# Laying a weight stream's units beside each other in memory, in sections of one, two, four and twelve

### What is the reference?

```python
def reference(x, c, w_ada, ..., w_in, ..., cmp_w1_k, ..., cmp_w1_v, ..., w_out, rel_bias):
    mod = silu(c) @ w_ada + b_ada                     # 2048 x 6144
    shift, scale, gate = split(mod, 3)
    h = rms_norm(x, pre_norm) * (1 + scale) + shift   # 512 tokens x 2048
    proj = h @ w_in                                   # short conv, FoX and NSA inputs, their gates
    y_a = short_conv(...)                             # gated convolution heads
    y_f = forgetting_attention(...)                   # 6 heads of 128
    y_n = native_sparse_attention(...)                # 6 heads; compress (cmp_w1), select, window
    y = concat(y_a * silu(z_a), y_f * silu(z_f), y_n * silu(z_n)) @ w_out
    return x + gate * rms_norm(y, post_norm)
```

### What was edited?

The units, their order, their sizes, their slots in `w_raw` and every wait stay. What changes is where the rows of a unit lie in `stream`. The 295 units are taken in sections of twelve (`SECTION`), and the sections take turns (`BESIDE`): in the first, the units stay one behind the other; in the second, the rows of two units lie beside each other, so that row p of the second unit follows row p of the first; in the third those of four; in the fourth those of all twelve; then again from one. A unit's DMA then reads 128 rows of the same length as before, but from row to row it goes on by the width of the whole stripe (`pitch`): for units of 1024 words 4 KB, 8 KB, 16 KB or 48 KB. The host packs the array accordingly.

```diff
-UNIT_AT = [sum(n for _, _, n in LOADS[:u]) for u in range(NL)]
+SECTION, BESIDE = 12, (1, 2, 4, 12)
+
+
+def stripes():
+
+    at, base, u = [], 0, 0
+    while u < NL:
+        n = min(BESIDE[u // SECTION % len(BESIDE)], NL - u)
+        widths = [w for _, _, w in LOADS[u:u + n]]
+        at += [(base, sum(widths), sum(widths[:i])) for i in range(n)]
+        base, u = base + P * sum(widths), u + n
+    return at
+
+
+STRIPE = stripes()
...
-                src = stream[P * UNIT_AT[u]:P * (UNIT_AT[u] + n)].rearrange("(p n) -> p n", p=P)
+                base, pitch, col = STRIPE[u]
+                src = stream[base:base + P * pitch].rearrange("(p n) -> p n", p=P)[:, col:col + n]
                 sp.dma_start(w_raw[:, u % NRAW, 0:n], src).then_inc(raw_in[u % NRAW], 16)
...
-    return np.concatenate(blocks)
+    rows, u = [], 0
+    while u < NL:
+        n = sum(base == STRIPE[u][0] for base, _, _ in STRIPE)
+        rows.append(np.concatenate(blocks[u:u + n], axis=1).reshape(-1))
+        u += n
+    return np.concatenate(rows)
```

More of the change, by code:

```diff
@@ L1629, in weight_stream @@
             n, half = where
-            blocks.append(ada[half * HALF:(half + 1) * HALF, n * P:(n + 1) * P].T.reshape(-1))
+            blocks.append(ada[half * HALF:(half + 1) * HALF, n * P:(n + 1) * P].T)
             continue
@@ L1641, in weight_stream @@
             c0 = K_F + (2 * p + hh) * P
-            blocks.append(inw[8 * half:8 * half + 8, :, c0:c0 + P].transpose(2, 0, 1).reshape(-1))
+            blocks.append(inw[8 * half:8 * half + 8, :, c0:c0 + P].transpose(2, 0, 1).reshape(P, -1))
             continue
@@ L1653, in weight_stream @@
             block = np.concatenate([inw[k:k + step, :, c0:c0 + w] for c0, w in parts], axis=2)
-        blocks.append(np.ascontiguousarray(block.transpose(1, 0, 2)).reshape(-1))
-    return np.concatenate(blocks)
+        blocks.append(np.ascontiguousarray(block.transpose(1, 0, 2)).reshape(P, -1))
+    rows, u = [], 0
[4 more added lines that the diff above has]
+    return np.concatenate(rows)
 def column_inputs(c, pre_norm, b_ada, conv_w, post_norm, pe_k, pe_v):
```

### Where does the old version spend its time?

How to read it: one execution, slowest core, us unless ns; L and a number is a source line. 1 busy time by engine, 2 the same in 40 slices (tenths; PEclk the granted TensorE clock), 3 DMA queues, 4 the chain that set the end, 5 groups by cost and what they waited for, 6 DMA issues and landing times.

```text
span 501.0 us, 5921 instructions; the slowest of 8 cores (495.4 to 501.0 us)
## 1 busy us (share of the span) xinstructions
PE 450.7 (90%) x2252; PEld 301.0 (60%) x2252; DVE 285.3 (57%) x459; ACT 157.7 (31%) x267; POOL 1.4 (0%) x5
## 2 busy tenths in 40 slices
PE   1868989997997899999898999999998999999984
PEld 0556867876775688565576546787644554556531
DVE  2997798867888876224122555766875444343202
ACT  3654235433534431221011232455531213022002
POOL 0000000000000000000000000000000000000000
PEclk9988999998999899999989899999999999999998
DMA  8999999999999968999999999999799999999993
GB/s 216 322 323 327 316 330 316 290 310 309 309 313 337 319 227 246 290 338 325 323 310 307 337 289 323 328 295 269 221 311 332 341 309 333 327 331 314 291 295 127
DMA packets 46023, 151.26 MB, mean 302 GB/s; under 512 B 5365, under 2 KB 6405, under 8 KB 45484
## 3 DMA queue, kind: packets, MB, share of 16 engines
q1 hardware_dynamic: 45628, 149.56, 93.6%
q10 hardware_dynamic: 336, 1.32, 1.0%
q0 software_dynamic: 32, 0.01, 0.0%
HBM read 150.33 MB, written 0.55 MB: 301 GB/s over the span
## 4 chain that ended last, share of the span: by engine, by line
PE 60%; DMA 21%; DVE 10%; ACT 3%; issue 3%; SPq 2%; DVEq 0%; ACTq 0%
DMA w_raw<-stream 19%; PE bank L780 9%; PE bank L643 7%; PE bank L645 7%; PE bank L644 7%; DVE w_raw L1281 4%; PE bank L801 4%; PE bank L749 3%; PE bank L862 2%; PE bank L864 2%; PE bank L863 2%; PE bank L688 2%; PE bank L791 2%; PE bank L691 2%; DMA rel<-rel_bias 2%
## 5 line engine op out<-in xcount | busy, mean ns | idle before, releaser
L1018 ACT ACTIVATE w_hi<-w_raw 128x512 fp32r<-128x512 f32 (+6 forms) x71 | 58.0, 826 | 139.2 <-DMA w_raw<-stream 120.4
L1221 DVE TENSOR_TENSOR w_lo<-w_raw,w_hi 128x512 fp32r<-128x512 f32 (+6 forms) x71 | 66.0, 939 | 22.5 <-ACT w_hi L1018 21.8
L780 PE MATMUL bank<-w_raw,xo_mix 128*64 128x512 f32 (+2 forms) x288 | 72.0, 564 | 1.8 <-ACT staged L1142 1.8
L688 PE MATMUL bank<-h_hi,w_hi 128*128 128x512 f32 x112 | 33.9, 448 | 18.9 <-ACT h_hi L1075 18.8
L643 PE MATMUL bank<-w_hi,h_hi 128*128 128x512 f32 (+1 forms) x128 | 46.0, 360 | 3.6 <-DVE w_lo L1221 3.6
L645 PE MATMUL bank<-w_hi,h_lo 128*128 128x512 f32 (+1 forms) x128 | 43.7, 341 | 0.0
L644 PE MATMUL bank<-w_lo,h_hi 128*128 128x512 f32 (+1 forms) x128 | 43.7, 341 | 0.0
L1281 DVE CUSTOM_DVE_ANT_0 w_raw<-w_raw,c_bc,cols 128x2048 f32<-128x2048 f32 x16 | 37.6, 2351 | 10.4 <-DMA w_raw<-stream 10.4
L780 PEld LDWEIGHTS bank<-w_raw,xo_mix 128*64 128x64 f32 x288 | 22.0, 138 | 30.5 <-issue 27.2
L1281 DVE CUSTOM_DVE_ANT_0 w_raw<-w_raw,c_bc,b 128x2048 f32<-128x2048 f32 x16 | 38.5, 2406 | 3.2 <-DMA w_raw<-stream 3.2
L688 PEld LDWEIGHTS bank<-h_hi,w_hi 128*128 128x128 f32 x112 | 22.1, 207 | 28.4 <-ACT h_hi L1075 20.2
(11 more groups left out here) (214 smaller groups left out, 633.0 us busy)
## 6 DMA issues: line engine op xcount, KB each, us to landing
w_raw<-stream SPq DMA_DIRECT2D x233, 512.0 KB, 10.8
w_raw<-stream SPq DMA_DIRECT2D x18, 448.0 KB, 12.4
w_raw<-stream SPq DMA_DIRECT2D x18, 256.0 KB, 10.3
x_sb<-x SPq DMA_DIRECT2D x3, 1024.0 KB, 12.7
w_raw<-stream SPq DMA_DIRECT2D x7, 320.0 KB, 11.3
w_raw<-stream SPq DMA_DIRECT2D x8, 274.0 KB, 9.5
w_raw<-stream SPq DMA_DIRECT2D x8, 262.0 KB, 8.2
x_sb<-x ACTq DMA_DIRECT2D x1, 1024.0 KB, 9.1
```

The costliest lines, as they stand in the source:

```text
L688: pe.matmul(bank[m][:, :], hi[:, cs[m]], h_hi[:, k, :], start=k == 0, stop=False)
L780: mm = pe.matmul(dst[rows, 0:n], xo_mix[:, k, 0:OWN], raw(w)[:, ws], start=k < 2, stop=k >= KT - 2)
L1018: act.activation(split(w)[0], raw(w), ACT.Copy).then_inc(hi_done, 1)
L1221: dve.tensor_tensor(lo, raw(w), hi.bitcast(F32), ALU.subtract).then_inc(lo_done, 1)
```

### How long did it take before?

| what | value |
|---|---|
| time, median of 3 runs | 506.16 us (505.87 to 507.6) |
| the profiled execution's own time | 502.9 us |
| its span on the slowest core (3) | 501.0 us; the eight cores 495.4 to 501.0 us |
| TensorE (PE) busy | 450.7 us, 90% |
| VectorE (DVE) busy | 285.3 us, 57% |
| ScalarE (ACT) busy | 157.7 us, 31% |
| moved by DMA | 151.26 MB, mean 302 GB/s |
| mean granted TensorE clock | 0.976 to 0.986 of full speed |

### What was predicted before the run?

The prediction took the weight stream to bound the kernel, with TensorE close behind. Transfers, waits and instructions at 0 each summed to 0, so it expected 506.6 us, with 503.5 to 513.0 us as the range.

### Did it help?

The edit cost 1.5% of the run time.

| | before | after |
|---|---|---|
| median of 6 runs each, same chip | 506.63 us (504.38 to 508.54) | 515.95 us (512.91 to 531.04) |
| ratio after / before, 95% interval | | 1.0154 (1.0115 to 1.0194) |
| span of the slowest core in the profiled execution | 501.0 us | 513.7 us |

The kernel became slower by 1.54%; of 506.63 us that is 7.8 us. The ratio leaves disturbed runs out, which is why it is less than that of the two medians, 1.018.

What follows compares the result with a forecast made beforehand.

Steps and rivals of the forecast that it cites:

- What bounds the kernel: Whole kernel: bound by its weight stream, TensorE close behind; DMA engines busy 99, 95 and 96% from 30 to 480 us.
- Number and size of the packets: Stream's queue: 45628 packets with 149.56 MB, 3.28 KB each, should stay as they are with rows further apart.
- The sum of zero: Whole kernel: transfers 0, waits 0, instructions 0, sum 0, leaving the spread between builds, about half a microsecond.
- the term of the transfers: Stream's queue: 0, if each packet still takes 0.164 us.
- priced at 1% as an illustration: Sections with two, four and twelve units beside each other: packets longer by 1% would add 3.5 us.
- The conversion: Stream's queue: longer packets lengthen its 469 us busy time in proportion to the affected share, nearly all on the path.
- slower case: Rows 48 KB apart, a quarter of the units, collide in memory, take 8% longer: 9.4 us more; slower by over 0.3%: 0.35.

### Why was the prediction wrong?

**The main cause.** Transfers of units whose rows of 4 KB lie 8 KB apart, and less so those with four or twelve units beside each other, are served more slowly, packet by packet; it is the step of 8 KB and not distance as such that costs. (What happens inside the memory no run shows.) With every full unit's rows 8 KB apart and nothing between them the kernel was 5.9% slower (ratio 1.0589) and a 4 KB packet took 210.5 ns; with the rows 12 KB apart instead the loss was 0.3% (1.0031) and the packet took 195.0 ns. With all units in pairs it was 2.9%, and with 4 KB of padding after each pair of full rows 0.5%. The step isn't the whole account: with the 8 KB step everywhere and nothing between the rows, packets took 218.4 and 215.4 ns in the two stretches up to 330 us but 201.1 after, where 12 KB gave 197.4; and with twelve beside each other a step of 44 KB cost as much as one of 48 KB (201.2 and 202.5 ns). In the changed kernel the 4 KB packets of the pair sections rose from 202.7 to 216.3 ns, those of four and twelve from 200.2 and 199.2 to 203.4 and 203.2 ns.

**What bounds the kernel: right.** The prediction said that the stream sets the time and that a slower transfer has almost nowhere to hide. The stream's packets took 439.8 us per DMA engine before and 448.1 us after, 8.3 us more; the time rose by 0.0154 x 506.63 = 7.8 us, so little of it was hidden.

**Number and size of the packets: right.** 45628 packets and 149.56 MB before and after.

**The sum of zero: the failed step.** From packets equal in number and size the prediction concluded that the term of the transfers is zero, and gave 506.6 us with 513.0 us as its upper end; the median was 515.95 us. That a packet's duration may depend on where its neighbours lie was named as the thing that the rows can't show, and then priced at 1% as an illustration. Over all full units it rose by 2.5% (199.5 to 204.5 ns). The conversion itself held: by it, a packet time longer by 448.1 / 439.8, 1.9% over all sizes, on the 469 us that the queue was busy, would have been 8.9 us, against 7.8 us measured. The range should have covered 2 or 3% at a DMA share of 0.95 to 0.99.

**Which layout would be the worst: wrong.** The prediction's slower case put 8% on the sections with rows 48 KB apart, on the thought that more distance means more trouble, and its 515.5 us (9.4 us on the 506.16 us measured first) is close to the measured time by the wrong route. Those packets rose by 2.0%; the pairs, with the smallest step, by 6.7%. With the pairs alone in place the loss was 1.00%, with four and twelve alone 0.79%, and with twelve everywhere 1.62%, less than the 2.88% of pairs everywhere. That the time of the slower case came near is luck.

**Padding, and how near the stream is to what memory gives.** The Trainium skill's page DMA: Bandwidth & Descriptors, under Latency and other measured facts, tells of copies of 128 rows between tensors in device memory, which fell to about half their rate at row pitches of some MB and came back with 4 KB of padding; it advises to pad the pitch by a few KiB or to lay tiles out contiguously, and calls the aliasing of memory channels behind it an inference. The runs here agree with its remedy at a pitch of 8 KB (2.9% without the padding, 0.5% with it), where the loss is far smaller. The Trainium skill's page HBM Reference, under Specifications (TRN2), has two cores share one memory domain, with about 358 GB/s each. The profile before has a mean of 302 GB/s with slices of up to 341 GB/s on its slowest core, so the stream runs not far below that share. That this is why a layout which memory serves a little less evenly can be felt is argued, not measured: no run here left a core out.

**What a neighbour does.** With every unit in a pair the kernel lost half of what it lost with each unit alone and an empty gap as wide as the row after each row (1.0288 against 1.0589). Part of that is that only 178 of the 233 full units have the step of 8 KB in the pairs, the others standing beside a shorter unit or alone; with the gap all have it. The packets of those 178 took 207.3 ns, against 210.5 with the gap and 194.4 for the contiguous units of the kernel in which only one section in four stood in pairs, all on one chip. A pair uses every 4 KB block, though each of its two transfers reads only every second one, and with 11 us from issue to landing for a 512 KB unit several units are in flight together. That they make up for each other is a possible reason for the rest, and is not shown by itself.

**The clock.** In the changed kernel's profile the granted clock of TensorE fell from 0.95 to 0.89 in the stretch from 30 to 180 us. With all units in pairs it stayed at 0.95 there and 0.99 later, and the kernel was still 2.9% slower. The kernels with the pairs alone and with four and twelve alone lost 1.00 and 0.79%, which add up to 1.8%, and most of their cores had a clock of 0.97 to 0.99; so the layout can account for the whole 1.54% without the clock. That a lower clock can go with some microseconds more is seen in the profiled execution with the pairs alone: cores 6 and 7, at 0.93, took 503.5 and 497.5 us, the six others, at 0.977 to 0.987, 488.3 to 495.8 us. How much the lower clock added in the changed kernel stays open.

### What carries over to other kernels?

Where a kernel lives on the rate of its stream, the step from row to row in memory belongs to the cost of a transfer, even if packets, bytes and waits stay the same. Keep units contiguous, or, where rows of 4 KB must lie apart, pad the step and measure it: here 12 KB cost 0.3 to 0.5%, and 8 KB cost 2.9 to 5.9%. Don't take it for a rule on even and odd multiples of 4 KB: 44 and 48 KB cost alike. And when the rows can't price a change of layout on a queue that is 95% busy, don't write zero: look at the mean duration of a packet first when the result comes, and widen the range by what a few per cent of it would cost.

### What did the runs show of the hardware that was not expected?

- The loss isn't monotone in the step. Ratios with everything in one layout: 8 KB with an empty gap 1.0589, 8 KB in pairs 1.0288, 12 KB with an empty gap 1.0031, 12 KB in padded pairs 1.0051, 28 to 48 KB with twelve beside each other 1.0162.
- Rows of 3.5 KB at a step of 7 KB were not slower (169.0 against 168.4 ns a packet), in the same kernel in which rows of 4 KB at 8 KB took 210.5 ns.
- The same step of 8 KB costs very different amounts within one kernel. With the empty gap a 4 KB packet took 218.4, 215.4 and 201.1 ns in the stretches from 30, 180 and 330 us, each of 150 us; at 12 KB it took 191.4, 196.5 and 197.4. The reason stays open.
- The DMA share doesn't show it: 0.99 before and 1.00 after in the first stretch, while the rate fell from 316 to 306 GB/s. GB/s beside a full share does.
- Contiguous units with as much empty memory behind each cost 0.9% (1.0087, 1.0042 to 1.0133). The reason stays open.
